# A hybrid-mixer, attention and mLSTM network on one core: the four matmuls on a constant in front of seven stages

## The chip, the cores and the metric

The kernel runs on one core of a Trainium2 chip. The metric is the device time of one execution in microseconds (us). TensorE (PE) multiplies; PEld is its weight load, which overlaps with matmuls. VectorE (DVE), ScalarE (ACT) and GpSimd (POOL) work element by element, SyncE (SP) issues the large DMA transfers. Each engine runs its own list of instructions in order; a semaphore tells one engine that another has got to some point.

## The reference

An input of 256 tokens by 1024 features goes through two layers, in f32. The core of it:

```python
# layer of first_block: FFN, hybrid mixer, FFN, each on a modulated norm
u = _modulate(_rmsnorm(h, norm_ffn1[l]), sh1, sc1)
h = h + 0.5 * g1 * _swiglu(u, w_ffn1_up[l], w_ffn1_down[l])
u = _modulate(_rmsnorm(h, norm_mix[l]), sh2, sc2)
h = h + g2 * _hybrid_mixer(u, w_in[l], ...)        # convolution branch and gated delta rule
u = _modulate(_rmsnorm(h, norm_ffn2[l]), sh3, sc3)
h = h + 0.5 * g3 * _swiglu(u, w_ffn2_up[l], w_ffn2_down[l])
...
# then: final norm; differential attention and an MLP (4096 wide, relu squared);
# an mLSTM (4 heads) and an MLP; a last norm. Every stage begins with
def rmsnorm(x, g):
    xf = x.astype(jnp.float32)
    y = xf * lax.rsqrt(jnp.mean(xf * xf, axis=-1, keepdims=True) + EPS)
    return (y * g.astype(jnp.float32)).astype(x.dtype)
```

The matrices are large (254 MB are read from memory in one execution), the rows few.

## The kernel before, in words

Everything is kept transposed: features on the 128 partitions, the 256 tokens along the free axis. The residual `hT` is a tile of 128 x 8 x 256. Seven stages follow one another, each on its own norm: `ffn("f1")`, `mixer`, `ffn("f2")`, `attention`, `mlp("m0")`, `mlstm`, `mlp("m1")`. Each engine has a program with these functions in this order, and semaphores hold the programs together.

**Weights.** A slab is up to 1024 rows by 256 columns of a weight matrix, 1 MB, which SP loads into one of four buffers `raw`. Matmuls in f32 precision are made of three in a faster format: ScalarE rounds a half slab into `w_hi` (L1021), VectorE (first half, L1469) and POOL (second half, L549) put what is left over into `w_lo`. The activations are split alike, `u_hi` and `u_lo` (together `u_hl`). For each 128 x 128 tile of weights PE runs hi x hi, hi x lo and lo x hi, all at L591, with 256 tokens as the moving side. A slab of 16 weight tiles is 48 such matmuls. A half slab waits for its `w_lo`.

**Between two stages.** When the last columns of a stage are added to `hT`, VectorE squares them (L1484), and PE sums the squares over the partitions with a matrix of ones, in four pairs of matmuls (L615, `squares`) into PSUM bank 2. The last of them releases ScalarE's root (L1045, `rms`); then VectorE takes the reciprocal (L1506, `rstd`) and scales `hT` into `uf` by pairs of columns (L1501). ScalarE rounds each pair into `u_hi` (L1053; L1056 in the stages with a shift), and VectorE forms `u_lo` (L1517, or L1521 with a shift). Each finished pair raises `u_ready`. The stage's first slab waits for the pairs one by one (`ready` in `half`): six matmuls can run on the first pair, then the second pair is needed. In the mLSTM the first matmuls are those of the gates (L926), which wait for all four pairs.

**The lines of the change.** Between the last sum of squares and the first slab PE's program has a call of `warm(4)`: four matmuls of 512 columns of the constant tile `cst` with the identity, into bank 7. They wait for nothing beyond PE's own order, raise no semaphore, and nobody reads what they leave in bank 7. There are seven such calls, one in front of each stage. The norms `final` (ahead of attention's own norm) and `final2` (ahead of the output) have none.

The first FFN has one more thing: after its first products ScalarE waits until the rows of attention's position bias, which were computed at the start, have been written to memory by a DMA (`brow_out`, ahead of L1076).

Of the kernel before, what the change touches and what calls it, by code (L numbers as in the profile page):

```python
# [274 lines left out]
def build(nc, A, out):  # L275
# [6 lines left out]
    def at(name, shape, dt, offset):  # L282
        size = 4 * int(np.prod(shape[1:]))
        assert offset + size <= end, (name, offset, size)
        return nc.alloc_sbuf_tensor_at(name, shape, dt, offset=reserved + int(offset)).ap()

    with ctx:
# [12 lines left out]
        cst = at("cst", [P, C_np.shape[1]], F32, 96 * KB)  # L300
# [28 lines left out]
        def cs(name):  # L329
            a, n = C_at[name]  # L330
            return cst[:, a:a + n]
# [83 lines left out]
        def bank(i):  # L415
            return ps[i][:, :]
# [136 lines left out]
        def _(pe):  # L553
# [50 lines left out]
            def u_ready(norm):  # L604
                return s("u_ready"), 4 * SPLIT.index(norm)

            def warm(n):
                for _ in range(n):
                    pe.matmul(bank(7), cs("ident"), cst[:, 0:512], start=True, stop=True, skip_group_check=True)

            def squares(norm, c):
                v = NORMS.index(norm)
                pe.wait_ge(s("sq_ready"), 4 * v + c + 1)
                for k in (2 * c, 2 * c + 1):
                    mm = pe.matmul(bank(2)[:, 0:S], cs("ones"), uf[:, k, :], start=(k == 0), stop=(k == KD - 1))  # L615
                if c == 3:
                    mm.then_inc(s("ss_ready"), 1)

            def ffn(name, norm, then):
                ups, downs, mods = ADA[name]  # L620
                ready = u_ready(norm)
                for i in range(11):
                    for t in range(2):
                        slab((name, i, t), (name, i, t), U, ready=ready if i == 0 else None)
                    if i in ups:
                        ada_sums(ups[i])
                    if i - 1 in ups:
                        mod_sums(ups[i - 1])
                for g in range(4):
                    for q in range(3):  # L630
                        slab((name + "d", g, q), (name + "d", g), MIDS, q, 3, (s("mid_ready"), MID[name]))
                    if g in downs:
                        ada_sums(downs[g])
                    if g in mods:
                        mod_sums(mods[g])
                    if g:
                        squares(then, g - 1)
                squares(then, 3)
# [9 lines left out]
            def mlp(name, norm, then):  # L648
                columns(name, 16, U, u_ready(norm))
                for g in range(4):  # L650
                    for q in range(4):
                        slab((name + "d", g, q), (name + "d", g), MIDS, q, 4, (s("mid_ready"), MID[name]))
                    if g:
                        squares(then, g - 1)
                squares(then, 3)
# [50 lines left out]
            def mixer():  # L706
                for i, _ in enumerate(fill_pieces(FIRST)):
                    if i == 3:
                        gates()
                    if i == 7:  # L710
                        gate_sums()
                for b, key in ((5, ("ada", 12)), (6, ("mod", 12))):
                    pe.wait_ge(bank_free[b], plan.bank(*key)[1] + 1)
                for hh in range(2):
                    pieces = fill_pieces(FILL[hh])

                    def fill(place):
                        for _ in range(FILLS[hh].get(place, 0)):
                            next(pieces)
                    fill("pre")  # L720
                    delta(hh, fill)
                    for _ in pieces:
                        pass
                follow.next("d_dp")
                pe.wait_ge(s("yb_ready"), 2)
                columns("wb", 4, U)
                columns("wo", 4, (mg_hi, mg_lo), (s("mg_ready"), 0), then="ffn2")
# [194 lines left out]
            def mlstm():  # L922
# [55 lines left out]
                pe.wait_ge(s("m_bcread"), 3)  # L978
                columns("mo", 4, U, (s("m_ready"), 0), then="mlp1")

            warm(4)
            ffn("f1", "ffn1", "mix")
            warm(4)
            mixer()
            warm(4)
            ffn("f2", "ffn2", "final")
            for c in range(4):
                squares("attn", c)
            warm(4)
            attention()  # L990
            warm(4)
            mlp("m0", "mlp0", "mlstm")
            warm(4)
            mlstm()
            warm(4)
            mlp("m1", "mlp1", "final2")

            for c in range(4):
# [1081 lines left out]
```

## Time and profile before

| | us |
|---|---|
| median of 3 runs | 1689.58 (1689.15 to 1689.95) |
| the profiled execution | 1690.33 |
| its span, first to last instruction | 1688.5 |
| mean granted clock of TensorE | 0.948 |
| PE busy | 1524.3 (90% of the span) |
| DVE, ACT, POOL busy | 828.6, 690.7, 508.6 |

How to read it: PE's matmuls are pipelined, so a duration is longer than the distance between two starts. The granted clock is the share of full speed that PE is allowed: 1.00 or 0.50 at any moment, and something between as the mean of a stretch. "Idle before" in square brackets is how long an engine had nothing to do ahead of an instruction, and the name behind the arrow is the one that ended the wait. "Issue" means that the profile shows nothing that was waited for. Two executions of the same kernel differ by some tenths of a microsecond here.

### The profile page before, as it was taken

The numbers are of one execution on the slowest core, as the hardware profiler recorded it, in microseconds if no ns is written. First come the engines' busy times: TensorE is split into PE (matmuls) and PEld (weight loads), VectorE is DVE, ScalarE is ACT, GpSimd is POOL, SyncE is SP. The second block draws the span as 40 slices with busy tenths as digits, with TensorE's granted clock in tenths as the row PEclk, the third lists the DMA queues.
The fourth block names the chain that finished last, engine by engine and source line by source line (L and its number), as shares of the span: only waits on it lengthen the run. The fifth ranks groups of instructions, "written<-read, shape, count | busy, mean of one in ns | idle before, by whom it ended". The sixth has DMA issues, their size and how long they took to land.

```text
span 1688.5 us, 30721 instructions
## 1 busy us (share of the span) xinstructions
PE 1524.3 (90%) x13577; PEld 1421.7 (84%) x13577; DVE 828.6 (49%) x1133; ACT 690.7 (41%) x961; POOL 508.6 (30%) x209
## 2 busy tenths in 40 slices
PE   5799999797987899899999898699999798899998
PEld 2699998686877787889999797589999597789997
DVE  0432335768676645673334533664433543754333
ACT  1343434543424442444444244535533355445432
POOL 0334432221112211334344242034444141234442
PEclk8899999898988999999999999699999898899999
DMA  9667683732212433336656363046565243245551
GB/s 325 172 219 256 197 277 118 256 104 72 77 51 76 153 123 127 125 125 225 225 169 203 115 200 125 1 137 188 175 200 175 72 154 101 73 127 187 189 185 39
DMA packets 236356, 258.31 MB, mean 153 GB/s; under 512 B 8442, under 2 KB 215744, under 8 KB 236224
## 3 DMA queue, kind: packets, MB, share of 16 engines
q1 hardware_dynamic: 229968, 252.13, 45.5%
q10 hardware_dynamic: 6255, 4.22, 1.3%
q8 instruction: 107, 1.75, 0.4%
q14 instruction: 26, 0.21, 0.0%
HBM read 253.71 MB, written 2.62 MB: 152 GB/s over the span
## 4 chain that ended last, share of the span: by engine, by line
PE 77%; DVE 12%; DMA 4%; ACT 4%; issue 3%; POOL 0%; SPq 0%; DVEq 0%; ACTq 0%
PE ps L591 63%; PE ps L799 4%; DMA bias_rows<-brow 2%; PE ps L565 2%; PE ps L615 2%; DVE w_lo L1469 1%; DVE uf L1501 1%; DVE rstd L1506 1%; DMA raw<-in_w_ada 1%; DVE mt L1604 1%; PE ps L574 1%; ACT w_hi L1021 1%; PE ps L863 1%; PE ps L849 1%; PE ps L926 1%
## 5 line engine op out<-in xcount | busy, mean ns | idle before, releaser
L591 PE MATMUL ps<-u_hl,w_hi 128*128 128x256 f32 x4544 | 849.2, 289 | 43.3 <-DVE w_lo L1469 16.6
L549 POOL TENSOR_TENSOR w_lo<-raw,w_hi 128x1024 fp32r<-128x1024 f32 (+1 forms) x204 | 508.1, 2492 | 1158.0 <-ACT w_hi L1021 1158.0
L591 PEld LDWEIGHTS ps<-u_hl,w_hi 128*128 128x128 f32 x4544 | 724.9, 196 | 66.8 <-issue 53.8
L591 PE MATMUL ps<-u_hl,w_lo 128*128 128x256 f32 x2272 | 651.0, 287 | 0.0
L1021 ACT CAST w_hi<-raw 128x1024 fp32r<-128x1024 f32 (+1 forms) x408 | 410.4, 1038 | 216.4 <-PE ps L591 198.3
L1469 DVE TENSOR_TENSOR w_lo<-raw,w_hi 128x1024 fp32r<-128x1024 f32 x204 | 310.0, 1522 | 317.8 <-ACT w_hi L1021 317.2
L591 PEld LDWEIGHTS ps<-u_hl,w_lo 128*128 128x128 f32 x2272 | 444.9, 196 | 0.0
L591 PE MATMUL ps<-mid_hi,w_hi 128*128 128x256 f32 x864 | 244.8, 283 | 0.0
L591 PE MATMUL ps<-mid_hi,w_lo 128*128 128x256 f32 x864 | 243.1, 281 | 0.0
L591 PE MATMUL ps<-mid_lo,w_hi 128*128 128x256 f32 x864 | 243.1, 281 | 0.0
L591 PEld LDWEIGHTS ps<-mid_hi,w_hi 128*128 128x128 f32 x864 | 162.7, 188 | 1.0 <-issue 0.8
L591 PEld LDWEIGHTS ps<-mid_lo,w_hi 128*128 128x128 f32 x864 | 162.7, 188 | 0.2
L591 PEld LDWEIGHTS ps<-mid_hi,w_lo 128*128 128x128 f32 x864 | 162.6, 188 | 0.0
L1885 DVE TENSOR_TENSOR mt<-sil 128x512 f32<-128x512 f32 x32 | 22.2, 693 | 92.6 <-ACT sil L1335 92.6
L565 PE MATMUL ps<-raw,cpad 128*32 128x512 f32 x288 | 40.2, 676 | 18.7 <-ACT cpad L1111 9.9
L1076 ACT CAST mid_hi<-mt 128x512 fp32r<-128x512 f32 x22 | 13.6, 619 | 96.8 <-DVE mt L1556 84.1
L1335 ACT ACTIVATE sil<-ps 128x512 f32<-128x512 f32 x32 | 19.2, 599 | 82.3 <-PE ps L591 82.3
L615 PE MATMUL ps<-uf,cst 128*128 128x256 f32 x144 | 40.3, 412 | 9.3 <-DVE uf L1484 9.3
L1556 DVE TENSOR_TENSOR mt<-sil,ps 128x512 f32<-128x512 f32 x22 | 15.1, 688 | 67.3 <-PE ps L591 67.3
L1534 DVE TENSOR_TENSOR hT<-hT,ps 128x512 f32<-128x512 f32 x16 | 11.0, 688 | 67.0 <-PE ps L591 67.0
L615 PEld LDWEIGHTS ps<-uf,cst 128*128 128x128 f32 x144 | 27.1, 204 | 17.6 <-DVE uf L1484 13.1
L1069 ACT ACTIVATE sil<-ps 128x512 f32<-128x512 f32 x22 | 13.2, 598 | 67.8 <-PE ps L591 67.8
(320 smaller groups left out, 1361.7 us busy)
## 6 DMA issues: line engine op xcount, KB each, us to landing
raw<-in_mlp_w SPq DMA_DIRECT2D x64, 1024.0 KB, 5.2
raw<-in_w_ffn_up SPq DMA_DIRECT2D x44, 1024.0 KB, 5.1
raw<-in_w_ada SPq DMA_DIRECT2D x36, 1024.0 KB, 5.5
raw<-in_w_in SPq DMA_DIRECT2D x30, 1024.0 KB, 5.1
raw<-in_w_ffn_down SPq DMA_DIRECT2D x16, 1024.0 KB, 6.0
raw<-in_attn_w_in SPq DMA_DIRECT2D x12, 1024.0 KB, 4.9
raw<-in_mlstm_w_in SPq DMA_DIRECT2D x12, 1024.0 KB, 5.1
raw<-in_w_ffn_down SPq DMA_DIRECT2D x8, 768.0 KB, 4.5
```

The lines of the kernel that those rows point to most:

```text
L549: pool.tensor_tensor(w_lo[half][:, 0:k, :], src, w_hi[half][:, 0:k, :].bitcast(F32), ALU.subtract).then_inc(low_ready(n, h)[0], 1)
L565: mm = pe.matmul(bank(b)[32 * k:32 * k + 32, :], cpad[:, 4 * a + k, :], raw4[r][:, k, :], start=(a == 0), stop=(a == 1), skip_group_check= ...
L574: mm = pe.matmul(bank(b)[:, q:q + 1], row_at(p)[:, q * P:(q + 1) * P], cs("ones")[:, 0:1], start=True, stop=True, skip_group_check=True)
L591: mm = pe.matmul(bank(b)[:, m * S:(m + 1) * S], a, c[:, k0 + kt, :], start=(first and m == 0 and kt == ks.start and q == 0), stop=(last an ...
L615: mm = pe.matmul(bank(2)[:, 0:S], cs("ones"), uf[:, k, :], start=(k == 0), stop=(k == KD - 1))
L799: mm = pe.matmul(bank(b)[rows, o:o + CH], left[rows, n, h, :], right(rows, n, h), start=True, stop=True)
L849: mm = pe.matmul(bank(4)[rows, h * P:(h + 1) * P], bmat[rows, n, h, :], rr[rows, h, :], start=True, stop=True)
L863: mm = pe.matmul(bank(5)[rows, h * P:(h + 1) * P], attm[rows, n, h, :], vn[rows, h, :], start=True, stop=True)
L1021: act.copy(w_hi[t % HALVES][:, 0:k, :], src).then_inc(hi_ready, 1)
L1335: act.activation(r, two(b), ACT.Relu).then_inc(bank_free[b], 1)
L1469: dve.tensor_tensor(w_lo[half][:, 0:k, :], src, w_hi[half][:, 0:k, :].bitcast(F32), sub)\
L1885: link(dve.tensor_tensor(m, r, r, mul))
```

## The change

The helper `warm` and its seven calls are removed from PE's program. Everything else, and the order of all other instructions on every engine, stays.

```diff
-            def warm(n):
-                for _ in range(n):
-                    pe.matmul(bank(7), cs("ident"), cst[:, 0:512], start=True, stop=True, skip_group_check=True)
...
-            warm(4)
             ffn("f1", "ffn1", "mix")
-            warm(4)
             mixer()
-            warm(4)
             ffn("f2", "ffn2", "final")
             for c in range(4):
                 squares("attn", c)
-            warm(4)
             attention()
-            warm(4)
             mlp("m0", "mlp0", "mlstm")
-            warm(4)
             mlstm()
-            warm(4)
             mlp("m1", "mlp1", "final2")
```

## Rows read from the trace of the kernel before

**Rows 1.** The page: busy us (share of the span) and instructions of each engine
```profile
PE 1524.3 (90%) x13577; PEld 1421.7 (84%) x13577; DVE 828.6 (49%) x1133; ACT 690.7 (41%) x961; POOL 508.6 (30%) x209
```

**Rows 2.** Chain of waits around attention's start: start us, length us, what
```profile
962.84 0.48 ACT rms L1045
...
965.14 1.67 DVE uf L1501 x4
...
968.86 5.29 PE ps L591 x42
...
974.18 63.60 PE ps L591 x528
```

**Rows 3.** Timeline at attention's start: start, length, instruction, idle before and its releaser
```profile
962.64 3.60 PE L609 MATMUL ps<-cst 128*128 128x512 f32 x8
...
967.56 0.47 PE L591 MATMUL ps<-u_hl,w_hi 128*128 128x256 f32 x2 [1.32 <-DVE u_hl L1517]
```

**Rows 4.** List of PE's waits: total us, times, longest us
```profile
PE ps L591 <- DVE u_hl L1521: 9.5, 5, 4.9
...
PE ps L591 <- DVE u_hl L1517: 5.0, 6, 1.3
PE ps L926 <- DVE u_hl L1517: 4.8, 1, 4.8
```

**Rows 5.** Timeline of the norm `final`
```profile
953.16 0.47 ACT L1045 ACTIVATE rms<-ps,cc 128x256 f32<-128x256 f32 x1 [6.05 <-PE ps L615]
...
955.46 0.88 DVE L1501 SCALAR_TENSOR_TENSOR hT<-hT,prm,rstd 128x256 f32<-128x256 f32 x2
```

**Rows 6.** Timeline of PE at the low clock, in the mixer
```profile
693.77 0.63 PE L591 MATMUL ps<-u_hl,w_hi 128*128 128x256 f32 x2
...
694.41 0.63 PE L591 MATMUL ps<-u_hl,w_hi 128*128 128x256 f32 x2
```

**Rows 7.** Timeline of PE: first matmul after waits that have no burst in them
```profile
77.91 0.55 PE L591 MATMUL ps<-u_hl,w_hi 128*128 128x256 f32 x1 [6.67 <-DVE w_lo L1469]
...
353.05 0.36 PE L591 MATMUL ps<-u_hl,w_hi 128*128 128x256 f32 x1 [2.47 <-DVE w_lo L1469]
...
692.99 0.55 PE L591 MATMUL ps<-u_hl,w_hi 128*128 128x256 f32 x1 [5.45 <-issue]
...
957.12 0.79 PE L615 MATMUL ps<-uf,cst 128*128 128x256 f32 x1 [4.00 <-DVE uf L1484]
...
1340.33 0.55 PE L591 MATMUL ps<-u_hl,w_hi 128*128 128x256 f32 x1 [4.22 <-DVE w_lo L1469]
```

**Rows 8.** Stretches of 10 us: length, PE busy (matmuls), granted clock, DMA share, GB/s
```profile
77.91:87.91 10.00, 10.00 (x65) 0.76 0.76 250
334.48:344.48 10.00, 10.00 (x55) 0.61 0.62 203
353.05:363.05 10.00, 10.00 (x86) 1.00 0.66 208
692.99:702.99 10.00, 10.00 (x68) 0.79 0.32 107
957.12:967.12 10.00, 8.84 (x24) 0.86 0.00 0
1340.33:1350.33 10.00, 10.00 (x64) 0.73 0.60 176
...
279.79:289.79 10.00, 9.45 (x65) 0.83 0.00 0
...
967.56:977.56 10.00, 9.61 (x76) 1.00 0.37 108
```

**Rows 9.** The same view, the mixer's first matmuls alone
```profile
279.79:281.28 1.49, 0.95 (x6) 0.83 0.00 0
```

**Rows 10.** Chain of waits in the first FFN
```profile
41.00 33.92 DMA bias_rows<-brow
```

**Rows 11.** Stretches: the mLSTM's heads
```profile
1417.40:1458.40 41.00, 31.87 (x102) 0.67 0.00 1
```

## Prediction

> **What bounds the kernel now.** I read the page's busy line first: TensorE (PE) is busy for 1524.3 of 1688.5 us [rows 1], so nearly every microsecond that PE loses is one the kernel loses, unless PE soon afterwards waits for something that is late anyway. Next I looked for the line that the change takes out. Each burst of four matmuls is eight PE instructions (an f32 matmul runs as two). Their time is in PE's busy time, but busy time isn't cost: what counts is whether anyone waits for them.
>
> The chain of waits answers that. I take attention, the stage at 962 us, as the pattern. The chain goes from ScalarE's root (962.84) through VectorE's reciprocal and scaling (965.14), and returns to PE with the second pair of columns at 968.86; from 974.18 PE runs 528 matmuls in 63.60 us [rows 2]. The burst does not stand in that chain. The timeline says why: it starts at 962.64, lasts 3.60 us, and then PE still sits idle for 1.32 us until VectorE delivers u [rows 3]. All seven places show it in the list of waits: behind a burst PE waits for u each time, at most 4.9 us in the stages with a shift (two FFNs and mixer), 1.3 in attention and the MLPs, 4.8 in the mLSTM, whose first matmuls are the gates' [rows 4]. The instructions themselves are therefore worth 0.0 us.
>
> Could the burst slow the norm beside it? The norm `final` at 953 us has no burst. There the step from the start of the root to the first scaling is 955.46 - 953.16 = 2.30 us [rows 5]; beside a burst it is 965.14 - 962.84 = 2.30 us [rows 2]. Nothing is to be won there either.
>
> **What the change takes away.** What is left is PE's clock. The rows show it at two levels, 1.00 (2.4 GHz) and 0.50 (1.2 GHz). At 0.50 the three matmuls of a weight tile start 694.41 - 693.77 = 0.64 us after the last three [rows 6]; at 1.00 one takes 63.60/528 = 0.1205 us, three 0.36 us [rows 2]. Of each microsecond of dense work at the low level, (0.64 - 0.36)/0.64 = 0.44 us is lost.
>
> When does it fall? After 2.47 us of idling (until 353.05) the next ten microseconds are granted 1.00 throughout. After 4.00, 4.22, 5.45 and 6.67 us the mean over the next ten is 0.86, 0.73, 0.79 and 0.76 [rows 7, 8]. None of these waits has a burst in it. A mean c over 10 us is (1 - c) x 2 x 10 us at the low level: 2.8, 5.4, 4.2 and 4.8 us. The longest of this kind I found, from 334.48 (a few tiny matmuls first), is 7.8 us [rows 8]. Every wait of 4 us or more here is followed by a slow spell, which lasts 2.8 to 7.8 us into the work that follows.
>
> Without the burst PE has nothing from the end of the sums of squares, which release the root at 962.84, to the first weight tile at 967.56: 4.7 us for attention [rows 2, 3]. That lies among the waits that are followed by a slow spell, not with the 2.47 us that isn't.
>
> **The sum, place by place**, against the profiled execution (1690.33 us, of which 1688.5 are the span).
> - *Attention and both MLPs (first weight tiles at 967.56, 1124.27, 1489.04).* Now the ten microseconds after the first matmul are granted 1.00; one row stands for all three [rows 8]. For the new slow spell I take the mean of the three waits that are followed by these same weight tiles (77.91, 692.99, 1340.33): (4.8 + 4.2 + 5.4)/3 = 4.8 us. Its first 1.3 us cost nothing: six matmuls at the low level take 2 x 0.64 = 1.28 us, and the next pair of columns comes only 968.86 - 967.56 = 1.30 us after the first [rows 2, 3]. Cost: (4.8 - 1.3) x 0.44 = 1.5 us each, 4.6 us for three before rounding. PE runs on from there without a wait [rows 2], so nothing gives it back.
> - *Mixer and second FFN (first weight tiles at 279.79 and 751.23).* There the clock falls even with the burst, just after the stage has begun: mean 0.83, so 3.4 us low; one row stands for both [rows 8]. Up to the second pair of columns, for 1.49 us, u sets the pace; 0.83 over that piece is 0.5 us low [rows 9], so 2.9 us count now. After the change 4.8 - 1.5 = 3.3 us count: 0.4 x 0.44 = 0.2 us each, 0.4 us for both.
> - *First FFN (until 77.91).* Whatever it loses is swallowed: the DMA that writes the bias rows takes 33.92 us from 41.00 [rows 10], ScalarE waits for it, and PE idles 6.67 us in front of 77.91 [rows 7]. 0.0 us.
> - *mLSTM.* Behind its burst PE idles 4.8 us already [rows 4], as long as attention will without one, so by rows 7 and 8 its clock falls today as well. A longer wait lowers nothing further. 0.0 us.
>
> Sum: 4.6 + 0.4 = 5.0 us, so 1695.3 us for an execution like the profiled one. The median of the runs, 1689.58 us, lies 0.75 us below that execution; I predict 1694.6 us.
>
> The rows don't show these stages without their burst, so both ends count. With slow spells of 2.8 us everywhere it is 3 x (2.8 - 1.3) x 0.44 = 2.0 us, and (2.8 - 1.5 - 2.9) x 0.44 = -0.7 us at each of the two other places: 0.6 us in all. With 7.8 us everywhere it is 3 x 6.5 x 0.44 + 2 x 3.4 x 0.44 = 11.6 us. I stay with 4.8 us, because it comes from the same weight tiles after waits of the same kind.
>
> The Trainium skill ("TensorE: Matmul & The Clock Gate", section "Terms") prices throttled time at that time multiplied by one minus the granted share. By that rule the three stages would cost 3 x 4.8 x 0.5 = 7.2 us. The rows of this case come out lower: 0.44 instead of 0.5, since at the high level the matmuls don't start at quite twice the pace, and the wait for u covers the beginning.
>
> **The rivals.**
> - *The slow spells are short.* For it: the one after 957.12 lasts 2.8 us, and in front of it PE idled 4.00 us, nearly as long as it will here [rows 7, 8]. Against it: sums of squares followed there, and the three waits ahead of weight tiles gave 4.2 to 5.4. It would be +0.6 us: 1690.2 us.
> - *The clock stays up over these waits*, and the burst did nothing at all: 1689.6 us. For it only the wait of 2.47 us; against it all four from 4.00 us on.
> - *The spells are long*, as after 334.48: +11.6 us, 1701.2 us. That one began with tiny matmuls, which these stages don't have.
> - *Faster: the slow spells of the mLSTM's heads are dealt anew.* From 1417.4 to 1458.4 PE works in short pieces and the clock goes up and down: mean 0.67 over 41 us, so 27 us low [rows 11]. All of it starts some microseconds later against the clock's own changes. If the clock stayed up there, at most 27 x 0.44 = 11.9 us would come back: 5.0 - 11.9 = -6.9 us, 1682.7 us. To be counted as faster it must return more than 5.0 + 3.4 = 8.4 us, over two thirds of the whole. Against it: the pieces stay as short as they are, PE isn't busy in all of those 27 us, and a new deal can also go the other way.
>
> **How the numbers follow.** Forecast 0.63; short spells 0.20; clock stays up 0.05; long spells 0.07; faster by a new deal 0.05. 0.2% is 3.4 us, about what a measurement of this kernel can tell from no change, so slower means above 1693.0. The forecast's own range, with spells of 4.2 to 5.4 us, is 1693.3 to 1696; 0.05 of its 0.63 I leave below the bound, since spells elsewhere move too. Slower: 0.58 + 0.07 = 0.65. Within: 0.05 + 0.20 + 0.05 = 0.30. Faster: 0.05. The range reaches down to the short spells (1690.2) and most of the way to the long ones: 1690 to 1699.
>
> **What the profile after would show.** No rows of the constant matmuls. PE idle for about 4.7 us in front of attention and of both MLPs, with u arriving as long after the sums of squares as now. In the ten microseconds after the first weight tile of these three stages a mean of 0.73 to 0.79 where 1.00 stands today. About 1.5 us more from there to the stage's third weight slab, each time, and next to nothing more at the other four places. I am wrong if those three means stay at 1.00, if the norm's steps get shorter, or if the time moves at places that had no burst.

## The result and the profile after

The median after is 1694.68 us (8 runs, 1689.80 to 1698.78), before beside it 1689.24 us (8 runs, 1686.50 to 1691.10). The ratio is 1.0030, 95% interval 1.0016 to 1.0045: 2.7 to 7.6 us slower, 5.1 in the middle. The forecast was 1694.6. Both kernels scatter by several microseconds (4.6 in before, 9.0 in after, from the lowest to the highest run), not by the tenths that the three runs shown beforehand suggested. The clock's changes fall elsewhere in each traced execution, so a single trace is one draw. The profiled execution of after took 1691.39 us, which is in the lower half.

What was to be seen first is that the norm hasn't changed. The timeline of after at attention's start (start, length, instruction, idle before and its releaser):

```profile
961.97 0.48 ACT L1034 ACTIVATE rms<-ps,cc 128x256 f32<-128x256 f32 x1 [9.20 <-PE ps L611]
...
964.27 1.67 DVE L1490 SCALAR_TENSOR_TENSOR uf<-hT,prm,rstd 128x256 f32<-128x256 f32 x4
...
966.69 0.76 PE L591 MATMUL ps<-u_hl,w_hi 128*128 128x256 f32 x2 [4.76 <-DVE u_hl L1506]
```

From the root to the scaling it is 2.30 us, as in [rows 2, 5], and from the root to the first weight tile 4.72 us in both [rows 2, 3]. Only PE's idle time has grown, from 1.32 to 4.76 us. The list of PE's waits says it for the others (total us, times, longest us); compare [rows 4]:

```profile
PE ps L591 <- DVE u_hl L1510: 19.0, 3, 8.5
...
PE ps L591 <- DVE u_hl L1506: 14.3, 3, 4.8
...
PE ps L922 <- DVE u_hl L1506: 8.2, 1, 8.2
```

The clock then falls where that was forecast, but for less long: at attention and both MLPs the mean is 0.83 to 0.85, against 0.73 to 0.79 in the forecast. Ten microseconds from the first matmul of the mixer, the second FFN, attention, the first MLP, the mLSTM and the second MLP (length, PE busy and its matmuls, granted clock, DMA share, GB/s), in after:

```profile
280.22:290.22 10.00, 10.00 (x68) 0.81 0.00 0
749.88:759.88 10.00, 10.00 (x63) 0.74 0.00 0
966.69:976.69 10.00, 10.00 (x71) 0.83 0.38 109
1124.05:1134.05 10.00, 10.00 (x72) 0.85 0.16 38
1321.51:1331.51 10.00, 10.00 (x42) 0.83 0.00 0
1488.93:1498.93 10.00, 10.00 (x71) 0.83 0.15 39
```

Before, attention's row read 1.00 and 76 matmuls [rows 8]. The count is the handier figure: these stages are dense from here on, so each matmul that is missing after ten microseconds is 0.12 us that the stage ends later. PE is busy throughout, and slower: a busy share can't show this loss. The first FFN's loss is swallowed as forecast; the chain of after has the same transfer in it, and the first slab behind it follows on its end:

```profile
41.69 34.16 DMA bias_rows<-brow
...
77.47 1.24 DVE w_lo L1458
...
78.85 19.14 PE ps L591 x144
```

### The profile page after: what moved, and what is told of

It is laid out like the page before. It is cut to its first block, busy times and chain, and to the rows that moved or that the text cites. A ratio compares the mean times of both kernels' runs of the same rounds, so it can differ in the third digit from the quotient of the medians.

```text
span 1689.6 us, 30609 instructions
## 1 busy us (share of the span) xinstructions
PE 1501.1 (89%) x13521; PEld 1414.1 (84%) x13521; DVE 826.6 (49%) x1133; ACT 692.3 (41%) x961; POOL 507.9 (30%) x209
## 4 chain that ended last, share of the span: by engine, by line
PE 78%; DVE 12%; DMA 4%; ACT 3%; issue 2%; POOL 0%; SPq 0%; DVEq 0%; ACTq 0%
PE ps L591 63%; PE ps L795 4%; DMA bias_rows<-brow 2%; PE ps L565 2%; PE ps L611 2%; DVE w_lo L1458 1%; DMA raw<-in_w_ada 1%; DMA raw<-in_w_in 1%; DVE rstd L1495 1%; DVE sil L1593 1%; PE ps L574 1%; DVE uf L1490 1%; PE ps L845 1%; PE ps L922 1%; DMA cact<-in_c 1%
```

## Experiments

All ratios are against the kernel before on the same chip, with 95% intervals. The groups e1 to e4, e5 to e8, and e9 and e10 ran on different chips, so a difference between two of these runs is the difference of their ratios. A burst's size is the number of matmuls in `warm(n)`. PE's places are named by the stage that follows.

**e1: bursts only in front of attention and the MLPs.**

```diff
-            warm(4)
             ffn("f1", "ffn1", "mix")
-            warm(4)
             mixer()
-            warm(4)
             ffn("f2", "ffn2", "final")
...
-            warm(4)
             mlstm()
```

> The bursts are kept only in front of attention and the two MLPs, and taken out in front of both FFNs, the mixer and the mLSTM. My theory (the three clean places carry the cost, since only there the clock stays up today): +0.4 us against the kernel before, so 1689.0 to 1690.5, and granted 1.00 in the ten microseconds after the first weight tile of attention and both MLPs. Rival A (each of the seven bursts is worth the same, 5.4/7 = 0.8 us): +3.1 us, 1692.3. Rival B (any change of the bursts re-deals the low spells of mixer, attention and mLSTM, and the difference that was measured is that): some microseconds either way, unrelated to which bursts are kept.

Measured: 1.0020 (1.0011 to 1.0029), +3.4 us. My theory's +0.4 falls. The trace shows something that the trace of before didn't: the bursts that stayed did not hold the clock at attention and the first MLP.

```profile
969.44:979.44 10.00, 9.64 (x66) 0.83 0.38 108
1126.18:1136.18 10.00, 9.64 (x66) 0.83 0.14 41
1492.97:1502.97 10.00, 9.64 (x78) 1.00 0.14 41
```

66 + 66 + 78 = 210 matmuls instead of the 76 + 78 + 78 = 232 of a stage start at 1.00: 22 x 0.12 = 2.6 us lost at places with a burst.

**e2: the complement, bursts taken out in front of attention and the MLPs alone.**

```diff
-            warm(4)
             attention()
-            warm(4)
             mlp("m0", "mlp0", "mlstm")
...
-            warm(4)
             mlp("m1", "mlp1", "final2")
```

> The complement: the bursts are kept in front of both FFNs, the mixer and the mLSTM, and taken out in front of attention and the two MLPs. My theory: +4.6 us, 1693 to 1695, with a mean of 0.73 to 0.79 in the ten microseconds after the first weight tile of these three stages. Rival A (all seven alike): +2.3 us, 1691.5. Rival B (new deal elsewhere): the stretches between the first matmul and the third slab of these three stages are longer by clearly less than 1.5 us each, and the rest of the difference lies in mixer, attention's heads and mLSTM.

Measured: 1.0019 (1.0010 to 1.0027), +3.2 us, between my 4.6 and rival A's 2.3; the interval, 1.7 to 4.6 us, holds both. The three stages read:

```profile
966.93:976.93 10.00, 10.00 (x67) 0.79 0.37 108
1125.14:1135.14 10.00, 10.00 (x72) 0.85 0.16 39
1490.07:1500.07 10.00, 10.00 (x71) 0.83 0.15 38
```

210 again, 22 fewer than 232: 2.6 of the 3.2 us, which leaves little for rival B, a new deal elsewhere. The mixer and the second FFN have their bursts here, and are worse off than in after, which has none (68 and 63 matmuls):

```profile
280.83:290.83 10.00, 9.45 (x56) 0.66 0.00 0
748.53:758.53 10.00, 9.45 (x54) 0.66 0.01 2
...
749.30:755.90 6.60, 6.05 (x29) 0.50 0.00 0
```

The last row is why: the clock falls within the first microsecond of the stage's own work (it is low from 749.30, 0.8 us after the start at 748.53) and stays low for 6.6 us of it at least. In after it fell ahead of the second FFN's first weight tile:

```profile
748.20:754.90 6.70, 5.02 (x22) 0.50 0.00 0
755.00:759.88 4.88, 4.88 (x42) 1.00 0.00 0
```

There it was low from 748.2, the matmuls began at 749.88, and at 755.0 it was over: a spell about as long, but 1.7 us of it lay in the wait.

**e3: two matmuls in each of the seven bursts.**

```diff
-            warm(4)
+            warm(2)
             ffn("f1", "ffn1", "mix")
...
```

> Two matmuls in each burst instead of four: 1.9 us of work, so that PE idles about 3.0 us behind it in front of attention and the MLPs (2.47 us was not followed by a low spell, 4.00 us was). My theory: the clock falls at some of the three places and not at others, +1 to +4 us, 1690.5 to 1693.5. If a wait must be as long as 4 us to count: +0, as before. If any shorter burst is worthless: +5, as with none.

Measured: 1.0024 (1.0015 to 1.0033), +4.1 us: about as with no burst. The trace is worse than that of after at the three stages:

```profile
966.89:976.89 10.00, 9.99 (x60) 0.69 0.38 108
1124.07:1134.07 10.00, 10.00 (x61) 0.70 0.15 39
1491.72:1501.72 10.00, 10.00 (x70) 0.83 0.14 39
```

The wait behind the burst was 3.04 us at these stages. So behind 1.32 us the clock mostly stayed up, behind 3.04 it didn't, and a burst that ends too early is no half measure. The rows read beforehand had one wait near this size, 2.47 us without a low spell [rows 7, 8]. The same trace of before has another, 2.57 us, with one (0.83 over ten microseconds is 3.4 us low):

```profile
1362.78 0.54 PE L591 MATMUL ps<-u_hl,w_hi 128*128 128x256 f32 x1 [2.57 <-DVE w_lo L1469]
...
1362.78:1372.78 10.00, 9.34 (x63) 0.83 0.34 107
```

**e4: the waits filled**, with five in front of both MLPs as in front of attention.

```diff
-            warm(4)
+            warm(6)
             mixer()
-            warm(4)
+            warm(6)
             ffn("f2", "ffn2", "final")
...
-            warm(4)
+            warm(5)
             attention()
...
-            warm(4)
+            warm(9)
             mlstm()
```

> Bursts sized to fill the wait: 6 in front of the mixer and the second FFN (5.3 us of a wait of 5.4), 5 in front of attention and the MLPs (4.5 of 4.9), 9 in front of the mLSTM (7.9 of 8.4), 4 as before in front of the first FFN. My theory: the low spells that begin today just after the start of the mixer, of the second FFN and in front of the mLSTM's gates don't occur. Gain 2.9 us x 0.44 = 1.3 us at the first two each; at the mLSTM the gates' matmuls run 4.2 us at the low level, where about 0.47 is lost: 2.0 us. Together -4.5 us, 1684.5 to 1686, unless the waits behind the gates swallow the 2.0. Rival (clock after the wait decides nothing, the bursts help in another way): 1689, as before. If PE's burst runs past the arrival of u, the start is delayed by what it runs over: +0.2 us each.

Measured: 0.9977 (0.9968 to 0.9986), -3.9 us. All six starts behind a filled wait are at 1.00 (the first FFN, whose burst is unchanged, starts at 0.69); four of them:

```profile
279.66:289.66 10.00, 9.45 (x76) 1.00 0.01 2
749.90:759.90 10.00, 9.26 (x73) 1.00 0.01 2
965.57:975.57 10.00, 9.62 (x76) 1.00 0.39 108
...
1317.77:1327.77 10.00, 10.00 (x57) 1.00 0.00 0
```

In front of the second FFN the burst ends 0.13 us before the first weight tile, which still comes 5.44 us after the burst's start, as in before (745.79 to 751.23):

```profile
744.46 5.31 PE L609 MATMUL ps<-cst 128*128 128x512 f32 x12
749.90 0.47 PE L591 MATMUL ps<-u_hl,w_hi 128*128 128x256 f32 x2
```

**e5, e6, e7: one group taken out of e4**, so that each group is measured against six starts at 1.00. In e5 these are the bursts of attention and both MLPs, in e6 those of the mixer and the second FFN, in e7 that of the mLSTM; e7 against e4:

```diff
-            warm(9)
             mlstm()
```

> From the kernel with filled waits (e4_fill: -3.8 us against the kernel before, and not one low spell at a stage's start) the bursts of attention and both MLPs are taken out alone. If a place costs what the traces without a burst show there (0.6 to 1.0 us each from the sums of squares to the third slab): +2.4 us on e4_fill, so -1.4 against before, about 1689. If it costs what the prediction put (1.5 each): +4.6, so +0.8, about 1691. If the places cost nothing beyond a new deal of the low spells elsewhere: no fixed sign, and the stretches at the three starts are no longer than in e4_fill.

> From e4_fill the bursts of the mixer and of the second FFN are taken out alone. By the traces without a burst (0.5 to 1.2 us each): +1.5 us on e4_fill, -2.3 against before, about 1688. By the prediction's spell (3.3 us that count x 0.44 = 1.45 each): +2.9, -0.9 against before. If the mixer's later waits (for ScalarE at 303 and VectorE at 334) swallow its part: only the FFN's 0.7 to 1.4.

> From e4_fill the burst of the mLSTM is taken out alone. If the low spell at the gates counts, as the stretch from the sums to the third slab says (31.1 to 31.8 us without a burst, 29.2 filled): +2.0 to +2.6 us on e4_fill, -1.5 against before, about 1689. If the wait for w_lo behind the gates swallows it, as the prediction left open: 0, so -3.8.

Measured: e5 1.0001 (0.9993 to 1.0010), which is 4.1 us above e4; e6 0.9984 (0.9976 to 0.9993), 1.2 us above; e7 0.9978 (0.9969 to 0.9988), 0.2 us above. Each difference has the uncertainty of two intervals, some 2 us. The first comes out near the price of the prediction (4.6); its trace, as one draw, has 209 matmuls, 2.8 us. The second is small. The third is nothing, against my expectation of 2.0 to 2.6, although the trace of e4 begins the mLSTM faster (57 matmuls in ten microseconds; 37 to 44 in the nine traces with four or none there). The expectation's guess, that the wait for `w_lo` behind the gates swallows the gain, doesn't fit the traces. The wait is as long in e4 (first line) as in e7 (second line):

```profile
1335.01 0.55 PE L591 MATMUL ps<-u_hl,w_hi 128*128 128x256 f32 x1 [4.23 <-DVE w_lo L1469]
1335.20 0.55 PE L591 MATMUL ps<-u_hl,w_hi 128*128 128x256 f32 x1 [4.22 <-DVE w_lo L1468]
```

The gates began at 1317.77 in e4 and at 1316.43 in e7, so behind this wait e4 is still 18.77 - 17.24 = 1.5 us ahead. By the first tile of the second MLP (1484.44 and 1483.51) 0.4 us of it is left. In between e4 has a low spell in dense work, where e7, as far behind its gates, has none (again e4, then e7):

```profile
1365.40:1368.70 3.30, 3.30 (x17) 0.50 0.27 39
...
1362.70:1368.00 5.30, 4.51 (x38) 1.00 0.00 0
```

In e6, whose wait is filled too, the gates begin at 1317.95 and the second MLP at 1482.74: 164.8 us, where e4 takes 166.7 and e7 167.1. So in e4's trace later low spells take the gain and in e6's they don't; whether the medians agree for this reason isn't shown.

**e8: more bursts**, added to those of e4 in five waits inside the stages.

```diff
+                        if (name, i, t) == ("f1", 1, 1):
+                            warm(7)
                         slab((name, i, t), (name, i, t), U, ready=ready if i == 0 else None)
...
+                    if (kind, key) in (("ada", 11), ("mod", 12)):
+                        warm(4)
                     if kind == "ada":
...
                 follow.next("d_dp")
+                warm(5)
                 pe.wait_ge(s("yb_ready"), 2)
...
+                warm(4)
                 columns("mqk", 4, U)
```

> e4_fill with more bursts in waits that have none: 7 in the first FFN's wait for the bias rows (6.67 us in front of 77.91), 4 in front of the second modulation pair's sums in the mixer (4.04 us at 302.9) and of the third pair's last sums (4.62 at 334.5), 5 in front of the mixer's output columns (5.45 at 693.0), 4 between the mLSTM's gates and its first slab (4.22 at 1340.3). If every low spell behind a wait costs 0.44 of its length: 2.1 at the first, 1.8 at the fourth, 2.4 at the last, and up to 2.6 between them in the mixer if VectorE's and ScalarE's waits don't swallow it: -6 to -9 us on e4_fill, 1678 to 1681. If the waits for w_lo that follow swallow most: -2 to -3, about 1684. A burst that outlasts its wait delays by the overlap.

Measured: 0.9939 (0.9926 to 0.9951), -10.3 us, median 1678.88: the best version of the study, 6.4 us below e4. It is the larger of my two cases, at its lower end: the low spells behind these waits were for the most part on the path. The five bursts were not tried one by one. Behind the bias rows' wait and behind the gates the clock now stays up, where before it read 0.76 and 0.73 [rows 8]:

```profile
76.00:86.00 10.00, 9.83 (x74) 1.00 0.70 231
1334.00:1344.00 10.00, 9.37 (x78) 1.00 0.59 193
```

**e9 and e10: five instead of four in front of attention and both MLPs**, in e1 (e9) and in the kernel before (e10).

```diff
-            warm(4)
+            warm(5)
             attention()
...
-            warm(4)
+            warm(5)
             mlp("m0", "mlp0", "mlstm")
...
-            warm(4)
+            warm(5)
             mlp("m1", "mlp1", "final2")
```

> As e1_three (bursts only in front of attention and both MLPs), but of five matmuls instead of four, so that PE idles 0.46 us behind them instead of 1.32. e1_three cost 0.1 to 0.3% though it keeps those bursts, and its trace shows low spells of 3.4 us behind two of them. Leak theory (a burst of four leaves a wait that is sometimes followed by a low spell): all three stages at 1.00, and the time is that of e4_fill plus what e6_no_two and e7_no_mlstm showed (1.2 + 0.2 us): -2.4 us against before, about 1687.5. Rival (what e1_three lost lies in mixer, FFN and mLSTM, whose bursts it lacks): +3, as e1_three.

> The kernel before with five matmuls instead of four in front of attention and both MLPs, the other four bursts unchanged. Leak theory: before loses there in some executions; it gains 1 to 2.5 us, 1687.5 to 1688.5. Rival (the kernel before holds the clock at the three places every time, as in its one trace): 0, 1689.5.

Measured: e9 1.0003 (0.9995 to 1.0012), e10 1.0002 (0.9993 to 1.0012). In both traces all three starts read 1.00; those of e9:

```profile
966.62:976.62 10.00, 9.62 (x76) 1.00 0.39 108
1122.54:1132.54 10.00, 9.64 (x78) 1.00 0.14 34
...
1486.93:1496.93 10.00, 9.64 (x78) 1.00 0.15 38
```

Five instead of four brings e1 down by 2.9 us (within some 2 us), about what its trace had lost at attention and the first MLP (2.6). It brings the kernel before nothing. So a burst of four leaks in e1's executions and hardly in those of before; the theory that before leaks too is not borne out (the interval, -1.2 to +2.0 us, leaves room for a small leak). After and e9 differ in these three bursts alone: they are worth 4.6 us there, within some 3. Nor does e9 reach the -2.4 that I had added up from e6 and e7: prices taken from e4 don't simply add. e9 also lacks the burst of the first FFN, which no run takes out alone; in the trace of after its loss was swallowed.

**b_again and a_again: second traces.**

> The kernel before once more, for a second trace. Leak theory: a low spell of about 3.4 us after at least one of the three bursts in front of attention and the MLPs, though the first trace shows none. Rival: 1.00 at all three, as in the first.

> The kernel after once more, for a second trace: low spells of 2.8 to 5.4 us at the starts of attention and both MLPs, as in the first; stretches from the sums of squares to the third slab 0.6 to 1.4 us longer there than with a filled wait; and different low spells in mixer and attention's heads.

The second trace of before (1687.95 us) holds the clock at all three places, the second FFN's start is worse and the mixer's better than in [rows 8]:

```profile
280.67:290.67 10.00, 9.45 (x76) 1.00 0.00 0
747.81:757.81 10.00, 9.46 (x54) 0.66 0.01 2
966.20:976.20 10.00, 9.61 (x76) 1.00 0.38 108
1121.48:1131.48 10.00, 9.64 (x78) 1.00 0.15 36
...
1485.84:1495.84 10.00, 9.64 (x78) 1.00 0.14 37
```

The second trace of after (1691.05 us) has longer spells at the three places than the first:

```profile
964.96:974.96 10.00, 10.00 (x65) 0.76 0.38 109
1121.72:1131.72 10.00, 9.99 (x64) 0.75 0.14 37
1488.48:1498.48 10.00, 10.00 (x70) 0.82 0.16 38
```

65 + 64 + 70 = 199, 33 fewer than 232: 4.0 us; the first had 71 + 72 + 71 = 214, 2.2 us.

## Why the prediction was right, and where it wasn't

- *The burst itself is worth nothing, and the norm isn't touched.* Right: same 2.30 us, same arrival of u.
- *Without it the clock is low at the start of attention and the MLPs.* Right in all twelve starts traced without a burst there (after twice, e2, e5). The size was too large: (1 - c) x 20 over these twelve is 3.7 us on average (3.0 to 5.0), not 4.8. The formula holds with it: (3.7 - 1.3) x 0.44 = 1.1 us a place, 3.2 for three; the missing matmuls (18, 33, 22, 23: 24 on average) give 2.9. The forecast term was 4.6. In time, e2 says 3.2, e5 minus e4 says 4.1 and after minus e9 says 4.6, within some 2 to 3 us each. The sign that I had named, 1.5 us more up to the third slab, is smaller as well: 5, 6 and 7 missing matmuls in the first trace of after are 0.6 to 0.8 us each.
- *Mixer and second FFN, +0.4 us.* The step that failed in its reasoning. I took one trace's low spell of 3.4 us as what the burst of four does there. It is anything from none to 6.8 us (1.00, 0.83, 0.66 in the rows of before, its second trace and e2), because the clock falls after the stage has begun. Matmuls in the two stretches together: 130 to 138 in the five traces without a burst there (after twice, e1, e6, e9), 110 to 132 in four traces with a burst of four (before twice, e2, e10). By these few traces the burst of four buys nothing at the two places, and taking it out gives 11 matmuls back on average, 1.3 us, the other way than forecast; one that fills the wait gives 149 (e4).
- *First FFN 0.0.* Right by the chain. *mLSTM 0.0.* Right: 39 and 43 matmuls in the two traces of before, 42 and 38 in those of after. No run takes the burst of four out alone here; even the filled wait is worth only 0.2 us (e7).
- *The sum, 5.0 us.* That it agrees with the measured 5.1 to a tenth is luck: the term of the three places is 3.2 to 4.6 in time, 2 to 4 in the traced starts of after, the other term has the wrong sign in the traces, and the interval of the whole is 2.7 to 7.6. Both profiled executions of after lie below its median. What remains, some 1 to 3 us, isn't located. From the mixer's first weight tile to the second FFN's it is 471.4 and 467.1 us in the two traces of before, 469.7 in after and 467.7 in e2: two executions of one kernel differ there by 4.3 us, nearly as much as the whole effect, and a few draws can't tell a shift from chance. e1 and e9 together suggest that such shifts exist: with bursts taken out early in the program, two later starts whose bursts had stayed fell into low spells, and a fifth matmul there got the time back. Whether after pays for something of the kind elsewhere stays open.
- *The rivals.* That the spells are as short as 2.8 us is nearer to the traces than I thought, but in time the change is clear of no change. That the clock stays up is refuted by all twelve starts. A gain by a new deal in the mLSTM's heads didn't come.

## What to carry to other kernels

An instruction that computes nothing and that no one waits for can still carry time: look at PE's granted clock in the ten microseconds after each long wait, and count matmuls instead of busy time. If PE has to wait a few microseconds between dense stages, fill the wait nearly to its end; here bursts that stopped about 2 to 3 us early let the clock fall at nearly all starts, mostly inside the work, and were worth no more than none. Where executions differ by when the clock falls, read several traces before putting a price on one place.

## What the runs showed that I had not expected

- A burst of two is as bad as none: 1.0024 (e3) against 1.0030 (after), and at the start of the first MLP 61 matmuls against 72 and 64.
- The clock can fall when PE is already working again behind a wait: 0.8 us into the second FFN in e2, with 6.6 us of the following work at the low level.
- How full a wait must be: of the starts traced behind 1.32 us of idling (attention and the MLPs in before twice and e1) seven of nine read 1.00, behind 1.85 us (mixer and second FFN in before twice, e2 and e10) one of eight, behind 3.04 us (e3) none of three, behind 0.1 to 0.5 us (e4 to e10) all thirty.
